# Two blocks on eight cores: input projection, S5 recurrence and the second block's modulations in one stage

## The chip, the cores and the metric

One Trainium2 chip, all eight cores. Every core computes the whole first block and its own 256 rows of the second block's last stages. The metric is the time of one execution on the device in microseconds, on the slowest core.

## What is computed

The part of the reference that the change touches: the first block's norm, input projection, S5 mixer, short convolution, and the modulation vectors of the second block.

```python
def first_block(x, ...):                       # x: 1 x 2048 x 1024, one layer
    proj = einsum('bld,dc->blc', rmsnorm(h, norm_gain[l]), w_in[l])      # 1024 -> 3072 columns
    u_ssm, z_ssm, h_conv, b_conv, c_conv, z_conv = ...                   # 512 columns each
    y_ssm = s5_mixer(u_ssm, ...) * silu(z_ssm)       # 32 groups of 16 inputs, 64 complex states, a scan over the rows
    y_conv = short_conv_mixer(h_conv, b_conv, c_conv, conv_w[l]) * silu(z_conv)   # b * conv3(c * h)
    h = h + einsum('blc,cd->bld', concatenate([y_ssm, y_conv]), w_out[l])
    return rmsnorm(h, final_norm_gain)

def second_block(x, c, ctx, c_ctx, w_ada, b_ada, ...):
    mx = silu(c) @ w_ada[l] + b_ada[l]               # 1024 -> 6144, and the same for c_ctx
    ...
```

## The kernel before

The program is a row of stages. Each stage is a block with a program per engine and ends at a barrier of all engines; buffers of a stage (prefix fc, s5w, s5s, s5y) are given up there, those with prefix m or y1 live on. fp32 products are made as three fp32r products of rounded (hi) and remaining (lo) parts, by `three_products` (L113): the hi part is rounded by ScalarE, the lo part is the difference, made by VectorE or GpSimd (`minus_hi`, L119).

*First stage, `first_columns` (L139).* The input projection, transposed: 24 weight tiles of 128 columns, each times the 2048 rows of x in four blocks of 512. One weight tile by one block is a unit: 24 matmuls of 512 columns into one of six PSUM banks. The 16 units of U go first, block by block, while x is loaded, normalised (`factors`, `norm`, `rest`) and split; then GATE, and then H, C, B, Z for each of four tiles of the convolution, each weight tile over all four blocks. All of x, hi and lo, stays in SBUF. ScalarE takes U, GATE, H and Z out of the banks (L330, L333, L338, L344), VectorE takes C and B and computes the convolution (L430 to L440). SyncE loads weights two tiles ahead (L213); GpSimd stores u (s_uc), silu of the gate (s_z1) and the convolution's result (s_y1).

*Second stage, `s5_weights_and_conv_output` (L496).* Two things beside each other. VectorE makes the discretised S5 parameters: powers of a step (`complex_product`, small instructions), input ways w and output ways q (2048 and 2304 elements each). TensorE transposes w (L819) and multiplies q with the input matrix to kernels (L829), which go through DRAM (s_kernels) to a Toeplitz matrix. And TensorE multiplies the convolution's result with half of w_out, in 16 tiles of 128 rows (`project`, 24 matmuls each), ten before the S5 work and six behind it; ScalarE loads and rounds a tile's columns (`load_columns` L582, `columns_hi` L598), GpSimd makes their lo part and adds the rows of x (L641, L651).

*Third stage, `s5_scan_and_modulations` (L847).* 64 matmuls make the inputs of the states for each chunk of 8 rows (L961). Then the recurrence over 256 chunks runs in three parts, 15 steps within blocks of 16, 15 between blocks, 15 carried back (`times`, `add`; L905 to L913), on 11 of 16 pairs of groups by VectorE and on 5 by GpSimd. Beside it TensorE makes the modulations: c and c_ctx (two columns) times w_ada, 96 matmuls of 512 columns (L970), and at the end VectorE adds the bias (L994).

*Fourth stage, `s5_outputs` (L997).* The S5 outputs from states, ways, Toeplitz matrix and u. It is followed by the gate, the other half of w_out, and the second block.

## Time and profile before

| | us |
|---|---|
| three runs | 1924.22, 1924.67, 1991.27; median 1924.67 |
| profiled execution, span of its slowest core (core 0) | 1921.8 |
| spans of its eight cores | 1902.0 to 1921.8 |
| first stage, to the next stage's first instruction | 568.5 |
| second stage | 568.5 to 738.5 |
| third stage | 738.5 to 884.1 |

The profiled execution has no time of its own beside its span; the median of the runs is 2.9 us above the span. The profile comes from core 0. A row of the timeline gives start and length of an instruction (merged where they follow on each other, with xN), and in brackets the idle time before it and who ended it. A matmul's recorded length holds its way through the array, so consecutive ones overlap; the distance of starts is its cost. fp32 matmuls leave two records each. A DMA share over 1 means that more transfers were under way than the engines could work on.

### The profile page before, as it was taken

What the parts mean: (1) busy time and instruction counts of PE and PEld (TensorE: products, weight loads), DVE (VectorE), ACT (ScalarE), POOL (GpSimd) and SP (SyncE); (2) the same over time, 40 slices, a digit from 0 to 9 for tenths busy, and PEclk for the clock granted to TensorE, in tenths of its full rate; (3) what the DMA queues carried; (4) which work ended last, traced back from release to release, by engine and by line L of the source; (5) the groups of instructions that cost most, each with busy time, mean ns of one, the idle gap of its engine ahead of it and who ended that gap; (6) DMA issues with size and microseconds to landing.
All of it is one profiled execution on the core that took longest, in us unless ns stands there. A gap on an engine that the chain in (4) does not pass through costs nothing. (4 is left out here: it accounts for less than half of the span.)

```text
span 1921.8 us, 21165 instructions; the slowest of 8 cores (1902.0 to 1921.8 us)
## 1 busy us (share of the span) xinstructions
PE 1632.0 (85%) x8369; PEld 1333.2 (69%) x8369; DVE 1040.2 (54%) x1441; ACT 546.2 (28%) x804; POOL 407.2 (21%) x530
## 2 busy tenths in 40 slices
PE   5999999999967877774799679899999675669997
PEld 5788888888855663114778568688888565559996
DVE  4610032221208815996565377689999546745554
ACT  4521101011003112003444245233333243244442
POOL 0111000000004734996100144211111144200000
PEclk9999999999988998986899879999999887779999
DMA  7741101110019984740343544212222293236552
GB/s 241 219 104 66 61 28 39 39 28 33 0 47 219 206 147 154 237 174 2 119 149 110 168 143 135 67 62 88 75 96 89 76 256 90 67 131 219 179 186 97
DMA packets 128523, 223.18 MB, mean 116 GB/s; under 512 B 27636, under 2 KB 73892, under 8 KB 127140
## 3 DMA queue, kind: packets, MB, share of 16 engines
q1 hardware_dynamic: 101608, 154.18, 27.5%
q0 software_dynamic: 15488, 52.96, 7.8%
q10 hardware_dynamic: 11328, 14.68, 3.3%
q8 instruction: 67, 1.10, 0.2%
q14 instruction: 32, 0.26, 0.1%
HBM read 177.25 MB, written 44.54 MB: 115 GB/s over the span
## 5 line engine op out<-in xcount | busy, mean ns | idle before, releaser
L113 PE MATMUL fc_ps<-fc_x_hi,fc_w_hi 128*128 128x512 f32 (+1 forms) x800 | 306.6, 383 | 2.5 <-DVE fc_x_lo L119 2.5
L113 PE MATMUL fc_ps<-fc_x_hi,fc_w_lo 128*128 128x512 f32 (+1 forms) x800 | 305.7, 382 | 0.0
L113 PE MATMUL fc_ps<-fc_x_lo,fc_w_hi 128*128 128x512 f32 (+1 forms) x800 | 305.7, 382 | 0.0
L1930 DVE SCALAR_TENSOR_TENSOR mc_acc<-mc_ps,mc_taps,mc_acc 128x488 f32<-128x488 f32 (+2 forms) x324 | 216.6, 669 | 16.5 <-DVEq L1935 6.9
L113 PE MATMUL mc_ps<-m_h_hi,mc_w_hi 128*128 128x512 f32 (+1 forms) x480 | 171.6, 358 | 11.8 <-DVE mc_w_lo L119 6.1
L113 PEld LDWEIGHTS fc_ps<-fc_x_hi,fc_w_hi 128*128 128x128 f32 x800 | 151.8, 190 | 31.5 <-issue 2.8
L113 PEld LDWEIGHTS fc_ps<-fc_x_hi,fc_w_lo 128*128 128x128 f32 x800 | 151.6, 189 | 28.9
L113 PEld LDWEIGHTS fc_ps<-fc_x_lo,fc_w_hi 128*128 128x128 f32 x800 | 151.8, 190 | 28.6
L113 PE MATMUL mc_ps<-m_h_lo,mc_w_hi 128*128 128x512 f32 (+1 forms) x480 | 170.6, 355 | 0.0
L113 PE MATMUL mc_ps<-m_h_hi,mc_w_lo 128*128 128x512 f32 (+1 forms) x480 | 170.5, 355 | 0.0
L119 DVE TENSOR_TENSOR fc_w_lo<-fc_wt,fc_w_hi 128x1024 fp32r<-128x1024 f32 x24 | 29.3, 1225 | 174.0 <-ACT fc_w_hi L316 173.9
L113 PEld LDWEIGHTS mc_ps<-m_h_hi,mc_w_hi 128*128 128x128 f32 x480 | 91.2, 190 | 26.1 <-issue 6.7
L113 PE MATMUL ff_psg<-ff_h_hi,ff_wg_hi 128*128 128x256 f32 x352 | 101.0, 287 | 4.3 <-DVE ff_h_lo L119 4.3
L113 PE MATMUL ff_psg<-ff_h_lo,ff_wg_hi 128*128 128x256 f32 x352 | 100.8, 286 | 0.0
L113 PE MATMUL ff_psg<-ff_h_hi,ff_wg_lo 128*128 128x256 f32 x352 | 100.8, 286 | 0.0
L113 PEld LDWEIGHTS mc_ps<-m_h_lo,mc_w_hi 128*128 128x128 f32 x480 | 91.2, 190 | 12.9 <-issue 0.2
L113 PEld LDWEIGHTS mc_ps<-m_h_hi,mc_w_lo 128*128 128x128 f32 x480 | 91.1, 190 | 12.6
L970 PE MATMUL s5s_psm<-y_yt,s5s_cc 128*2 128x512 f32 x192 | 87.1, 611 | 12.6 <-DMA y_yt<-in_w_ada_dram 12.2
L113 PE MATMUL s5w_pso<-s5w_wo_hi,s5w_yc_hi 128*128 128x512 f32 x128 | 57.4, 448 | 45.9 <-POOL s5w_yc_lo L641 25.4
L1983 POOL DMA_DIRECT2D s_xbc<-mc_acc x54 | 29.3, 542 | 244.5 <-ACT mc_acc L1798 236.4
L482 POOL DMA_DIRECT2D s_y<-fc_place x16 | 8.6, 540 | 340.3 <-DVE fc_place L440 340.3
L1798 ACT ACTIVATE mc_acc<-mc_acc 128x512 f32<-128x512 f32 (+1 forms) x54 | 31.1, 576 | 165.0 <-DVE mc_acc L1930 165.0
(396 smaller groups left out, 3442.8 us busy)
## 6 DMA issues: line engine op xcount, KB each, us to landing
y_yt<-in_w_ada_dram SPq DMA_DIRECT2D x12, 2048.0 KB, 9.5
fc_wt<-in_w_mix_dram SPq DMA_DIRECT2D x24, 512.0 KB, 4.1
ff_wg<-in_w_gate_dram SPq DMA_DIRECT2D x22, 512.0 KB, 5.6
ff_wg<-in_w_up_dram SPq DMA_DIRECT2D x22, 512.0 KB, 6.4
ff_wd<-in_w_down_dram SPq DMA_DIRECT2D x22, 512.0 KB, 4.5
st_xc<-s_xbc SPq DMA_DIRECT2D x17, 640.0 KB, 9.6
m_x_rows<-in_w_mix_dram SPq DMA_DIRECT2D x20, 512.0 KB, 4.0
s_xbc<-mc_acc POOLq DMA_DIRECT2D x40, 256.0 KB, 2.3
```

The lines of the kernel that those rows point to most:

```text
L113: mm = nc.tensor.matmul(to, left[x], right[y], start=(first and p == 0), stop=(last and p == 2))
L119: return nc.vector.tensor_tensor(lo, x, hi.bitcast(F32), ALU.subtract)
L482: pool.dma_start(d["s_y1"][SC + t, :, cols(n)], y[:, cols(n)]).then_inc(y_stored[n], 16)
L970: mm = nc.tensor.matmul(psm[b][:, :], cc[:, k, :], w[:, b, k, :], start=(k == 0), stop=(k == KD - 1))
L1798: nc.scalar.activation(acc[:, s % AR, 0:size], acc[:, s % AR, 0:size], ACT.Silu).then_inc(silu, 1)
L1930: last = nc.vector.scalar_tensor_tensor(out=to[:, :, lo:hi], in0=of[:, :, lo + k - half:hi + k - half], scalar=taps[:, t, k:k + 1], in1=to ...
L1983: pool.dma_start(to, acc[:, s % AR, 0:size]).then_inc(stored[s % AR], 16)
```

## The change

The first three stages become two.

`first_columns_and_scan` holds the projection, the S5 weights, the chunk states, the recurrence and the modulations. The later 80 units are ordered in two halves of 40: first all tiles with blocks 0 and 1, then all with blocks 2 and 3. A group of four tiles (H, C, B, Z of one convolution tile, or the four of the gate) is run for one block and then for the other. The gate's group stands at the end of the first half and at the start of the second, with the same weights; the other 16 tiles' weights are loaded and split twice. x is held for two blocks only, so U runs over blocks 2, 3, 0, 1, and the columns of blocks 2 and 3 are loaded, normalised (with kept factors) and split a second time between units 30 and 45, through the two raw weight buffers (`columns_back`, `norm_back`, `columns_back_hi`, `columns_back_lo`). There are five banks instead of six. Between units stand: transposes behind units 10 to 13 of the 80, kernels behind 15 to 18, chunk states behind 20 to 27, and from unit 30 one of 24 pieces of the modulations behind every second unit (1 MB of w_ada each, four matmuls that write four quarters of one bank's partitions, with 32 stationary columns of which 30 are zero). ScalarE takes all of these out of the banks. VectorE alone runs the recurrence, on all 16 pairs: 4 steps from unit 29, the rest from unit 42. The states lie ordered by step, so that its operands are contiguous.

`conv_output` is what remains of the second stage: the 16 tiles of rows, with three pairs of banks in turn; SyncE loads a piece of the Toeplitz matrix and a piece of u behind each of the first eight tiles. `s5_outputs` reads the states at a stride, in two instructions for the two parts.

```diff
+    PARTS = (H, C, B, Z)
+    ORDER = (2, 3, 0, 1)
+    GROUP, GROUPS = 4, 10
+    KEPT = GROUPS // 2 - 1
+    GATES_AT = KEPT
...
+    RING, WS, RAW, OUTS, ROWS, TURNED = 5, 4, 2, 4, 4, 4
...
+        return 2 * (b // (LATER // 2)) + b % (2 * GROUP) // GROUP
...
+        g = b // (2 * GROUP)
+        return SC + GROUP * (g if g <= KEPT else g - 1) + b % GROUP
...
+        g = (i - SC) // GROUP
+        group = g if g <= KEPT else GROUPS - 2 - g
+        return (GATE, i % GROUP) if group == GATES_AT else (PARTS[i % GROUP], group - (group > GATES_AT))
...
+    weights_after = {last_use[i - WS - RAW] - FIRST: i for i in range(WS + RAW, ITEMS) if not BEFORE_BACK <= i < BEFORE_BACK + RAW}
+    weights_after = {max(b, i - SC - RAW): i for b, i in weights_after.items()} | {40: BEFORE_BACK, 41: BEFORE_BACK + 1}
+    back_after = {30: 0, 31: 1, 35: 2, 36: 3, 37: 4, 38: 5, 39: 6, 40: 7}
...
+    TURN_FROM, KERNELS_FROM, STATES_FROM = FIRST + 10, FIRST + 15, FIRST + 20
+    SCAN_FROM, SCAN_STOP, SCAN_ON = FIRST + 29, FIRST + 33, FIRST + 42
+    MOD_FROM = FIRST + 30
+    ROUNDS, AT_ONCE, M_ = 3, 4, 32
...
+        x_hi, x_lo = m.sb_r("x_hi", P, 2, KD, NB), m.sb_r("x_lo", P, 2, KD, NB)
...
+            def load_uc(u):
+                if u < 2:
+                    sp.wait_ge(k_made, 8)
+                else:
+                    sp.wait_ge(made, 2 * (u - 1))
+                for j in range(T8):
+                    sp.dma_start(uc[j * H1:(j + 1) * H1, u % 2, :, :],
+                                 d["s_uc"][j, 4 * u * H1:4 * (u + 1) * H1, :].rearrange("(g h) c -> h g c", h=H1)).then_inc(uc_in[u % 2], 16)
...
+            def load_ada(i):
+                if i < 2:
+                    sp.wait_ge(made, QP)
+                else:
+                    sp.wait_ge(ada_used, i - 1)
+                k, r = i % KD, i // KD
+                sp.dma_start(ada[:, i % 2, :], d["w_ada_2"][0, k * P:(k + 1) * P, r * WC:(r + 1) * WC]).then_inc(ada_in[i % 2], 16)
...
+            for b in range(LATER):
+                if b in weights_after:
+                    weights(weights_after[b])
+                if b == 18:
+                    for o in range(OUTS):
+                        sp.wait_ge(out_stored[o], 16 * (FIRST // OUTS))
+                    load_uc(0)
+                    load_uc(1)
+                if 20 <= b < 26:
+                    load_uc(b - 18)
+                if b == 27:
+                    load_ada(0)
+                    load_ada(1)
+                if b in back_after:
+                    columns_back(back_after[b])
+                if b >= 30 and b % 2 == 0 and (b - 30) // 2 + 2 < MODS:
+                    load_ada((b - 30) // 2 + 2)
...
+            def modulate(i):
+                r, k = i // KD, i % KD
+                if i == 0:
+                    pe.wait_ge(gated, 1)
+                elif k == 0:
+                    pe.wait_ge(copied, r)
+                pe.wait_ge(ada_in[i % 2], 16 * (i // 2) + 16)
+                for g in range(AT_ONCE):
+                    mm = nc.tensor.matmul(psm[M_ * g:M_ * g + M_, :], both[:, k, :], ada[:, i % 2, g * NB:(g + 1) * NB],
+                                          start=(k == 0), stop=(k == KD - 1))
+                mm.then_inc(ada_used, 1)
...
+                if TURN_FROM <= s < TURN_FROM + 4:
+                    if s == TURN_FROM:
+                        pe.wait_ge(w_ready, 1)
+                    turn_weights(2 * (s - TURN_FROM))
+                    turn_weights(2 * (s - TURN_FROM) + 1)
+                if KERNELS_FROM <= s < KERNELS_FROM + 4:
+                    if s == KERNELS_FROM:
+                        pe.wait_ge(q_ready, 1)
+                    kernels(2 * (s - KERNELS_FROM))
+                    kernels(2 * (s - KERNELS_FROM) + 1)
+                if STATES_FROM <= s < STATES_FROM + 8:
+                    chunk_states(2 * (s - STATES_FROM))
+                    chunk_states(2 * (s - STATES_FROM) + 1)
+                if s >= MOD_FROM and (s - MOD_FROM) % 2 == 0 and (s - MOD_FROM) // 2 < MODS:
+                    modulate((s - MOD_FROM) // 2)
...
+            def norm_back(e):
+                r = BEFORE_BACK + e
+                dve.wait_ge(loaded[r % RAW], 16 * (r // RAW) + 16)
+                dve.wait_ge(factors_kept, 2 * PER)
+                for k in range(KD):
+                    to = wt[:, r % RAW, k, :]
+                    last = nc.vector.scalar_tensor_tensor(out=to, in0=to, scalar=gain[:, k:k + 1],
+                                                          in1=kept_factors[:, e // AGAIN, e % AGAIN * P:(e % AGAIN + 1) * P],
+                                                          op0=ALU.mult, op1=ALU.mult)
+                last.then_inc(renormed, 1)
...
+            def within(k):
+                if k == 1:
+                    dve.wait_ge(kept, QP)
+                    then(nc.vector.memset(st[:, :, :, 0:1], 0.0))
+                times(carry, at_step(k - 1), a8, NSB)
+                tt(at_step(k), at_step(k), carry, ALU.add)
...
+                if SCAN_FROM <= u < SCAN_STOP or u >= SCAN_ON and done < SB - 1:
+                    done += 1
+                    within(done)
+                elif u >= SCAN_ON and done < SB + NSB - 2:
+                    for _i in range(3):
+                        done += 1
+                        between(done - SB + 1)
+                elif u >= SCAN_ON and done < 2 * SB + NSB - 3:
+                    carried(done - (SB + NSB - 2))
+                    done += 1
+                e = u - (FIRST + LATER // 2 - GROUP)
+                if e in (-3, -2):
+                    norm_back(e + 3)
+                if e == -1:
+                    columns_back_lo(0)
+                    columns_back_lo(1)
...
-        first_columns(nc, d, ident, ones)
         with Mem(nc, "y1") as y1:
             yt = y1.sb("yt", P, SSM_W // P, L)
             with Mem(nc, "m1") as m1:
+                q = m1.sb("q", P, 2, QP, T8 + 1, H1)
+                st = m1.sb("st", P, 2, QP, NC8)
+                first_columns_and_scan(nc, d, ident, ones, yt, q, st, d["s_kernels"], d["s_mod"])
                 uc = m1.sb("uc", P, G1, NC8)
-                vw = m1.sb("vw", P, 2, QP, P)
-                q = m1.sb("q", P, 2, QP, T8 + 1, H1)
                 toeplitz = m1.sb("toeplitz", P, G1, P)
-                a8 = m1.sb("a8", P, 2, QP)
-                s5_weights_and_conv_output(nc, d, vw, q, toeplitz, a8, ident, d["s_kernels"], uc, d["s_uc"], yt[:, :, :])
-                st = m1.sb("st", P, 2, QP, NC8)
-                s5_scan_and_modulations(nc, uc, vw, a8, st, d["c_2"][0], d["c_ctx_2"], d["w_ada_2"][0], d["b_ada_2"][0],
-                                        d["s_mod"], yt[:, :, :])
-                s5_outputs(nc, uc, st, q, toeplitz, yt, vw, ident)
+                conv_output(nc, d, toeplitz, ident, d["s_kernels"], uc, d["s_uc"])
+                s5_outputs(nc, uc, st, q, toeplitz, yt, ident)
```

What the change does to the order of instructions, at three places.

TensorE, end of the second stage's S5 work and start of the third stage, before. s5w_pst and s5w_psk are the banks of transposes and kernels, s5s_ps of chunk states, s5s_psm of the modulations.

```order
L113 MATMUL s5w_pso<-s5w_wo_hi,s5w_yc_lo 128x512
L819 MATMUL s5w_pst<-all_ident,y_yt 128x128 x32
L829 MATMUL s5w_psk<-m_q,s5w_bb 16x128 x64
L113 MATMUL s5w_pso<-s5w_wo_hi,s5w_yc_hi 128x512
```

```order
L113 MATMUL s5w_pso<-s5w_wo_hi,s5w_yc_lo 128x512
L89 UNCONDITIONAL_BRANCH
L953 UNCONDITIONAL_BRANCH
L961 MATMUL s5s_ps<-m_uc,m_vw 64x256 x64
L970 MATMUL s5s_psm<-y_yt,s5s_cc 2x512 x96
```

TensorE now, behind unit 10 and behind unit 30 of the 80 (fc_aux: transposes; fc_psm: modulations; m_st holds w for a time).

```order
L113 MATMUL fc_ps<-fc_x_hi,fc_w_lo 128x512
L433 MATMUL fc_aux<-all_ident,m_st 128x128 x8
L113 MATMUL fc_ps<-fc_x_hi,fc_w_hi 128x512
...
L113 MATMUL fc_ps<-fc_x_lo,fc_w_hi 128x512
L113 MATMUL fc_ps<-fc_x_hi,fc_w_lo 128x512
L474 MATMUL fc_psm<-y_yt,fc_both 32x512 x4
L113 MATMUL fc_ps<-fc_x_hi,fc_w_hi 128x512
```

Each of these groups has moved from a place of its own to one between two units of the projection; before, all 32, 64, 64 and 96 stood together.

SyncE, before, the first stage's weight loads, then the third stage's.

```order
L225 DMA fc_place<-in_x_turned_dram 128x2048
L243 DMA fc_taps<-in_conv_w_dram 128x4x1 x3
L213 DMA fc_wt<-in_w_mix_dram 128x1024 x20
...
L879 DMA s5s_bias<-in_b_ada_dram 2x6144
L883 DMA y_yt<-in_w_ada_dram 128x8x512 x12
L885 DMA s_mod<-s5s_row 2x6144
```

SyncE now, where the columns of blocks 2 and 3 come back (fc_wt<-in_x_turned_dram), around unit 40.

```order
L362 DMA y_yt<-in_w_ada_dram 128x2048 x2
L329 DMA fc_wt<-in_x_turned_dram 128x8x128 x2
L362 DMA y_yt<-in_w_ada_dram 128x2048
L329 DMA fc_wt<-in_x_turned_dram 128x8x128 x2
L362 DMA y_yt<-in_w_ada_dram 128x2048
L329 DMA fc_wt<-in_x_turned_dram 128x8x128
L322 DMA fc_wt<-in_w_mix_dram 128x1024
L329 DMA fc_wt<-in_x_turned_dram 128x8x128
L362 DMA y_yt<-in_w_ada_dram 128x2048
L322 DMA fc_wt<-in_w_mix_dram 128x1024
```

Weights, columns and w_ada now share one queue in one order, and the last piece of columns stands behind a weight load.

VectorE, one step of the recurrence before.

```order
L905 TENSOR_TENSOR s5s_t<-m_st,m_a 128x2x176
L906 TENSOR_TENSOR s5s_t<-m_st,m_a 128x2x176
L908 TENSOR_TENSOR s5s_carry<-s5s_t 128x176
L909 TENSOR_TENSOR s5s_carry<-s5s_t 128x176
L913 TENSOR_TENSOR m_st<-m_st,s5s_carry 128x2x176
```

VectorE now, around such a step in the second half (fc_v, fc_y: the convolution; the steps at L891 to L787 are the recurrence's).

```order
L765 COPY fc_v<-fc_tails 128x2
L769 TENSOR_TENSOR fc_v<-fc_ps,fc_y 128x512
L772 TENSOR_SCALAR fc_y<-fc_v,fc_taps 128x512
L774 SCALAR_TENSOR_TENSOR fc_y<-fc_v,fc_taps,fc_y 128x512 x2
L119 TENSOR_TENSOR fc_w_lo<-fc_wt,fc_w_hi 128x1024
L891 TENSOR_TENSOR y_yt<-y_yt,fc_a 128x32x15
L787 TENSOR_TENSOR y_yt<-y_yt,fc_a 128x32x15
L893 TENSOR_TENSOR y_yt<-y_yt 128x16x15
L787 TENSOR_TENSOR y_yt<-y_yt 128x16x15
L787 TENSOR_TENSOR m_st<-m_st,y_yt 128x32x15
```

The recurrence's steps have moved between the convolution and the splits of the weights.

## Rows read from the trace of the kernel before

**Rows 1.** The page, busy us of an engine, share of the span, instructions.
```profile
PE 1632.0 (85%) x8369; PEld 1333.2 (69%) x8369; DVE 1040.2 (54%) x1441; ACT 546.2 (28%) x804; POOL 407.2 (21%) x530
```

**Rows 2.** Windows: length; busy PE, PEld, DVE, ACT, POOL; clock; DMA share; GB/s.
```profile
120.00:360.00 240.00, 240.00 (x1061) 198.79 (x1060) 43.81 (x56) 31.43 (x43) 12.62 (x22) 1.00 0.17 52
568.00:738.00 170.00, 120.87 (x544) 93.55 (x544) 103.26 (x112) 32.11 (x41) 79.41 (x48) 0.85 0.82 179
738.00:884.00 146.00, 103.04 (x320) 25.94 (x320) 120.05 (x259) 17.50 (x30) 119.61 (x248) 0.87 0.53 174
```

**Rows 3.** Tile fc_ps: duration ns min/median/max, first and last start us.
```profile
L113 PE MATMUL fc_ps<-fc_x_hi,fc_w_lo x800: 278/389/628, 25.1 to 559.7; 128*128 128x512 f32 x147, 128*128 128x256 f32 x13
...
L344 ACT ACTIVATE fc_place<-fc_ps x16: 597/598/598, 282.7 to 560.1; 128x512 f32<-128x512 f32 x16
```

**Rows 4.** Timeline: start us, length us; first instructions of the next three stages.
```profile
568.51 0.33 SPq L552 DMA_DIRECT2D s5w_par<-in_ssm_steps_dram  x1
...
738.51 0.41 SPq L878 DMA_DIRECT2D s5s_cc<-in_c_dram  x1
...
884.05 1.80 POOL L1138 MEMSET s5y_q_lo<- 128x2048 f32 x1 [1.23 <-POOLq L92]
```

**Rows 5.** Timeline of TensorE, second and third stage.
```profile
668.36 0.66 PE L819 MATMUL s5w_pst<-all_ident,y_yt 128*128 128x128 f32 x4 [0.18 <-DVEq L772]
668.94 11.48 PE L829 MATMUL s5w_psk<-m_q,s5w_bb 64*16 64x128 f32 x128
680.36 0.50 PE L113 MATMUL s5w_pso<-s5w_wo_hi,s5w_yc_hi 128*128 128x512 f32 x1
...
745.37 10.58 PE L961 MATMUL s5s_ps<-m_uc,m_vw 128*64 128x256 f32 x96 [1.35 <-ACT m_st L980]
756.17 13.89 PE L970 MATMUL s5s_psm<-y_yt,s5s_cc 128*2 128x512 f32 x32 [0.21 <-ACTq L981]
```

**Rows 6.** VectorE: a small and large steps, recurrence, then the convolution.
```profile
596.01 0.18 DVE L672 TENSOR_TENSOR s5w_tmp<-s5w_pw 128x16 f32<-128x16 f32 x1
...
L672 DVE TENSOR_TENSOR s5w_tmp<-s5w_rev,s5w_bb x2: 2291/3317/4343, 617.7 to 625.6; 128x2048 f32<-128x2048 f32 x2
...
L905 DVE TENSOR_TENSOR s5s_t<-m_st,m_a x16: 714/874/893, 756.7 to 824.8; 128x352 f32<-128x352 f32 x15, 128x330 f32<-128x330 f32 x1
...
L905 DVE TENSOR_TENSOR s5s_t<-m_st,s5s_a x15: 195/197/392, 811.2 to 823.9; 128x22 f32<-128x22 f32 x15
...
827.59 0.50 DVE L905 TENSOR_TENSOR s5s_t<-s5s_carry,m_a 128x330 f32<-128x330 f32 x1
...
829.27 0.74 DVE L913 TENSOR_TENSOR m_st<-m_st,s5s_carry 128x330 f32<-128x330 f32 x1
...
239.15 0.69 DVE L430 TENSOR_TENSOR fc_place<-fc_ps,fc_place 128x512 f32<-128x512 f32 x1 [2.64 <-PE fc_ps L113]
...
240.41 1.54 DVE L433 SCALAR_TENSOR_TENSOR fc_place<-fc_place,fc_taps 128x512 f32<-128x512 f32 x2
...
258.36 1.22 DVE L119 TENSOR_TENSOR fc_w_lo<-fc_wt,fc_w_hi 128x1024 fp32r<-128x1024 f32 x1
```

**Rows 7.** Timeline of ScalarE: tiles 1, 10, 11 and 15 rounded.
```profile
586.60 0.61 ACT L598 ACTIVATE s5w_yc_hi<-s5w_yc 128x512 fp32r<-128x512 f32 x1
...
658.08 0.63 ACT L598 ACTIVATE s5w_yc_hi<-s5w_yc 128x512 fp32r<-128x512 f32 x1 [3.95 <-DMA s5w_yc<-s_y]
...
663.85 0.62 ACT L598 ACTIVATE s5w_yc_hi<-s5w_yc 128x512 fp32r<-128x512 f32 x1
...
718.37 0.63 ACT L598 ACTIVATE s5w_yc_hi<-s5w_yc 128x512 fp32r<-128x512 f32 x1 [8.23 <-DMA s5w_yc<-s_y]
```

**Rows 8.** Window 600 to 620; SyncE's queue in 685 to 720; issues 738 to 880.
```profile
600.00:620.00 20.00, 15.14 (x52) 11.23 (x51) 18.80 (x36) 2.68 (x3) 8.04 (x6) 0.83 1.12 205
...
q1 hardware_dynamic: 4299, 2.13, 55.6%
...
y_yt<-in_w_ada_dram SPq DMA_DIRECT2D x12, 2048.0 KB, 9.5
```

More of the change, by code:

```diff
@@ L442, in _, with carried @@
+            def carried(k):
+                now = carry[:, :, :, 0:NSB - 1]
+                times(now, ends[:, :, :, 0:NSB - 1] if k == 0 else now, a8, NSB - 1)
+                tt(at_step(k)[:, :, :, 1:], at_step(k)[:, :, :, 1:], now, ALU.add)
             factors(0)
             dve.wait_ge(vec, 16)
-            for q in range(PIECES):
-                norm(q)
-                if q < 2:
-                    split(2 * q)
-                    split(2 * q + 1)
-                    rest(q)
-                if q + 1 < PIECES:
-                    factors(q + 1)
-                if q >= 2:
-                    rest(q)
@@ new lines, in _ @@
+            for p in range(2, PIECES, 2):
+                norm(p)
+                factors(p + 1)
+                norm(p + 1)
+                if p + 2 < PIECES:
+                    factors(p + 2)
+                rest(p)
+                rest(p + 1)
+                if p == 4:
+                    dve.wait_ge(act_done, 1)
+                    tt(s(X), are, s(DT), ALU.mult)
+                    dve.sem_inc(for_act, 1)
+                    angles()
+                    dve.sem_inc(for_act, 1)
@@ L680, in complex_product @@
[L680 to L693 removed]
+            for k in range(KC2):
```

1069 lines of the change are left out of this document (577 added, 492 removed).

## The prediction

> **What bounds the kernel now.** I read the page first, then the busy time by windows, then the tiles and the timeline of the first 940 us, because the change ends there. The page [rows 1] shows TensorE busy for 85% of the span, so what can be gained lies in the other 15%: the reader is to see that these holes are not spread evenly. The windows [rows 2] give them. From 120 to 360 us TensorE is busy for all of 240 us at the full clock, VectorE for 43.8 and ScalarE for 31.4: the input projection is bound by TensorE alone and the other engines are four fifths idle. From 568 to 738 (S5 weights and the convolution's output rows) TensorE is busy for 120.9 of 170, with a DMA share of 0.82. From 738 to 884 (recurrence and modulations) it is busy for 103 of 146, VectorE and GpSimd for 120 each. So the second stage is bound by transfers and a chain, the third by the recurrence, the first by TensorE. Each stage ends at a barrier.
>
> The marks for the sum: the last matmul of the first stage starts at 559.7 us and its last bank is taken at 560.1; the next stage's first instruction is at 568.51 (8.4 later); the third begins at 738.51, the fourth at 884.05 [rows 3, 4]. The span is 1921.8 us, the median of the runs 1924.67: I add 2.9 us at the end.
>
> **The change, part by part.**
>
> *One unit.* A unit is one weight tile by one block of 512 columns, 24 matmuls. Silu of Z is taken from 282.7 to 560.1, with 51 units between the first and last [rows 3]: 5.44 us a unit, 0.227 a matmul. Both kernels have 96 units (16 for U, 80 later), so this part is the same.
>
> *TensorE's added work in that stage.* All of it now stands between the products of two units, where TensorE has no free time: it costs its full length. (a) 32 transposes: a group of four starts 0.58 us before what follows it, behind a wait of 0.18 for its bank [rows 5]; two groups per gap with both banks free cost 0.6 each, 8 x 0.6 = 4.8. (b) 64 kernel matmuls: 11.5 in one row. (c) 64 chunk-state matmuls. An fp32 matmul leaves two records: 96 records take 10.58, so 64 matmuls take 14.1 [rows 5]. (d) The modulations: 96 fp32 matmuls over 512 columns. 32 records, that is 16 matmuls, take 13.89, 0.868 each [rows 5]; in line, 96 would take 83. In the new code four of them write four different quarters of the partitions of one bank, with 32 columns of weights. The chunk states show two such neighbours side by side: 0.22 for 256 columns, where half of 0.868 is 0.434. If four overlap as those two do, 24 groups x 0.868 = 20.8. I take 24 with entering and leaving; ends 20.8 and 83. Sum 4.8 + 11.5 + 14.1 + 24 = 54.4.
>
> The Trainium skill, "TensorEngine Tiling (Array Packing)", Key Properties, says that changing the tiling mode drains TensorE. A product's record lasts 0.389 [rows 3] where the next starts after 0.227, so a drained tail would be 0.16; 40 insertions with two changes each would be 13 us by that rule. The rows show none: the kernels' row ends at 680.42 and the product behind it starts at 680.36 [rows 5]. The sum goes by these.
>
> *U's part.* The copies of the normalising factors and the later first spread move work on a chain that fills at the start. I walk it with the same durations and get block 1's x ready some 1 us later than now; take +1, ends -4 and +6. Deeper buffers for x speak for the lower end.
>
> *VectorE in the merged stage.* It has to free the banks of C and B and make w_lo. Small steps cost 0.2, the 2048-element ones 2.3 when GpSimd is quiet and up to 4.34 when it is not [rows 6]. Powers, some 55 small steps at 0.21, take about 12, under U's last four units (21.8); input ways 6 x 0.45 + 6 x 2.3 = 17 after the last split; five banks give it about 32. Output ways are two turns of 8 and 10. All hidden. The recurrence: 15 + 15 steps on all 16 pairs. With 330 elements a carried step takes 2.42 (827.59 to 830.01) [rows 6]; for 480 to 512 on VectorE alone, its reads no longer strided, I take 2.9. The convolution adds 2.8 for C (239.15 to 241.95) and 0.69 each for B and Z [rows 6], 4.2 per four units, and a split of 1.22 every two: 1.1 + 0.6 + 2.9 = 4.6 a unit, under 5.44. Hidden; price if not: see the rivals. ScalarE has splits, takes and about 32 copies of 0.6: far from bound.
>
> *Two waits that are new.* First, uc comes in pieces of eight transfers, each piece only when the piece two before it has been used, and behind a weight load that waits for a split. From the issue to the use there are about two units, 11 us; an issue is 0.33 us [rows 4], eight of them 3, plus a landing of 5 or so: I take 4 us in all, ends 0 and 10. Second, the columns of blocks 2 and 3 come back through the two raw weight buffers. The last piece stands behind a weight load that waits for the piece before; its own chain (load some 7, norm 2.4, hi 1.1, lo 1.2) ends half a unit after unit 44 wants it. Take 5, ends 0 and 12. SyncE's queue is behind both, TensorE waits for them.
>
> So the first stage's last bank is taken at 560.1 + 54.4 + 1 + 9 = 624.5 and the next stage begins at 632.9: **+64.4**.
>
> *The convolution's output rows.* Now 170 us (568.5 to 738.5). The pace is set by the columns: ScalarE asks for tile t+2 only after rounding tile t+1, so one load is under way at a time, and the rounding waits for it (3.95 us at 658.08) [rows 7]. The change takes away the S5 work between tiles 10 and 11 (662.9 to 680.4, about 18) and its arithmetic, and puts toeplitz into the same eight tiles as uc. In 600 to 620 the DMA engines' share was 1.12: they were full. Nine tiles are rounded from 586.60 to 658.08, 7.9 each, uc's loads among them; toeplitz's took 55.6% of 35 us, 19.5 in all, 2.4 a tile [rows 7, 8]. Eight tiles at 10.3 = 82. The six after them have no such load: a tile is 24 x 0.227 = 5.4 on TensorE, and the interval to 663.85, after the last of uc, is 5.8 [rows 7]; I take 6.2, so 37. The start to the second rounding is 18.1 now; without b, c, zeros and table loads 15.5. From the last rounding to the next stage 20.1 [rows 4, 7]. Sum 155, ends 135 (tiles at TensorE's pace after the fourth) and 170: **-15**.
>
> *The third stage goes*, 738.5 to 884.05: **-145.5**. *The S5 outputs* read the states at a stride in two halves: two instructions where one was; they stand beside 5.5 us of TensorE a step; +1.5 at the start, ends 0 and 6.
>
> Sum: 64.4 - 15 - 145.5 + 1.5 = -94.6. 1921.8 - 94.6 + 2.9 = **1830 us**. Every other stage is untouched.
>
> **The rivals.** *The output rows keep their length.* For: the columns' load, one at a time, sets their pace and is not changed, and uc and toeplitz now collide. Against: 18 us of S5 work is gone. +15: 1845.
> *VectorE becomes the bound.* The 15 steps of 352 elements now run from 756.7 to 811.2, 3.63 each; grown to 512 a step is 5.3 and a unit 7.0: 1.5 too many over some 28 units, +42: 1872. Against: those have GpSimd beside them and a stride of 16 elements [rows 6].
> *The four quarters don't overlap.* 83 in place of 24: +59, 1889, no change. Against: the chunk states do. The same page of the Trainium skill, Theoretical Speedup, promises up to 4 for 32 columns, which gives the 20.8.
> *SyncE's queue becomes a convoy: slower.* From unit 30 each second unit needs a 1 MB load of the modulations in the same queue as the weights, and each waits for TensorE's last use. Now 2 MB land in 9.5 us [rows 8]. If TensorE waited for each for 6 us, 24 x 6 = 144: 1974. It decides once a load lands over four units, 22 us, after its issue; I see half that.
>
> **How the numbers follow.** As summed 0.66; output rows unchanged 0.15; VectorE 0.08; no overlap 0.06; convoy 0.05. The range takes the unknown ends together: all low (3 less for the modulations, 9 for the waits, 5 for U, 15 of the output rows' 20) 1798, up to 1870, past the second rival; about 2 in 10 is left out. Two per cent, which is about what a measurement of this kernel can tell from no change, is 38 us: the first two cases and most of the third are faster by more: 0.87; same 0.08 (the overlap's and the third's rest); slower 0.05.
>
> **What would show it.** Right: one stage to about 625 with TensorE busy throughout and no mixed stage after it; four L474 matmuls starting together and 0.9 us a group; the output rows at about 10 us, then 6, in some 155; the fourth stage from about 788. Wrong: L474 in steps of 0.43 per record; TensorE waiting for VectorE's banks from unit 42 on; for fc_x_lo at unit 44 by more than 12 us; for the modulations' loads; or output rows over 170.

## The result and the profile after

The changed kernel takes 1877.5 us (median of 5 runs, 1875.0 to 1883.2) against 1924.7 for the kernel before: the ratio is 0.976, 95% interval 0.973 to 0.979. That is 47 us less, half of the 95 forecast, and 7.5 us above the upper end of the range. The profiled execution took 1876.8 us; its slowest core spans 1874.8. In some runs the cores of one die stay at a lower clock and the time is longer; medians below are over all runs of a kernel, ratios over the others alone, and where every run was like that (on the second chip) no ratio is given. For that reason I also give the median over all cores whose mean granted clock was 0.929 or more, called the cores at full clock. This mean is taken over the whole span, so it tells how much clock a core lost, and not where.

The view of the cores comes first, with span and mean granted clock of each.

```profile
core 0: 1834.7 us, clock 0.936
...
core 3: 1844.4 us, clock 0.935
core 4: 1860.6 us, clock 0.921
core 5: 1874.8 us, clock 0.919
```

Six cores end at 1833 to 1844, two neighbours, 4 and 5, at 1861 and 1875. The kernel before had 1902 to 1922. The time is that of the slowest core, so two questions have to be kept apart: why a core at full clock ends where it does, and why cores 4 and 5 end later. The next view is the merged stage by windows (length; busy PE, PEld, DVE, ACT, POOL; clock; DMA share; GB/s), first of core 0, then of core 5.

```profile
100.00:150.00 50.00, 50.00 (x222) 41.41 (x221) 35.28 (x79) 13.63 (x16) 5.03 (x6) 1.00 0.27 74
```

```profile
60.00:100.00 40.00, 39.31 (x158) 32.93 (x159) 25.29 (x57) 22.95 (x28) 7.14 (x8) 0.83 0.58 173
100.00:150.00 50.00, 50.00 (x192) 41.53 (x191) 25.13 (x69) 14.82 (x17) 7.09 (x8) 0.81 0.35 84
150.00:200.00 50.00, 50.00 (x192) 41.49 (x192) 28.18 (x27) 6.41 (x8) 1.12 (x2) 0.81 0.17 53
200.00:250.00 50.00, 50.00 (x244) 41.26 (x242) 22.19 (x24) 11.66 (x18) 1.08 (x2) 0.91 0.19 53
```

Both show TensorE busy all but throughout; only the clock column and the count tell them apart. Core 5 is granted 0.81 of the clock from about 64 to 225 us, and issues 192 matmuls in 50 us where core 0 issues 222. Its timeline gives the pitch of the products (start us, length us):

```profile
150.06 0.43 PE L113 MATMUL fc_ps<-fc_x_hi,fc_w_hi 128*128 128x512 f32 x1
150.32 0.43 PE L113 MATMUL fc_ps<-fc_x_lo,fc_w_hi 128*128 128x512 f32 x1
```

0.2625 us a product (149.80 to 150.59 is three) instead of 0.227. Over 160 us that is 160 x (1 - 0.227 / 0.2625) = 22 us.

Where the merged stage ends is read from the tile fc_ps, as in [rows 3]. The first two rows are core 0, products and last takes; the third is core 5.

```profile
L113 PE MATMUL fc_ps<-fc_x_hi,fc_w_lo x800: 280/389/415, 22.9 to 642.3; 128*128 128x512 f32 x147, 128*128 128x256 f32 x13
...
L599 ACT ACTIVATE fc_sz<-fc_ps x16: 597/598/598, 147.3 to 642.7; 128x512 f32<-128x512 f32 x16
```

```profile
L113 PE MATMUL fc_ps<-fc_x_hi,fc_w_lo x800: 280/389/628, 24.9 to 669.1; 128*128 128x512 f32 x147, 128*128 128x256 f32 x13
```

The forecast was 624.5. The next stages begin, on core 0, at these rows (to be held against [rows 4]):

```profile
654.36 0.33 SPq L1080 DMA_DIRECT2D co_dcol<-in_ssm_d_rows_dram  x1
```

```profile
804.11 3.55 POOL L1358 MEMSET s5y_q_lo<- 128x2048 f32 x2 [5.26 <-POOLq L92]
```

The output rows take 149.8 us (forecast 155), and the S5 outputs begin at 804.1 (forecast 788). On core 5 the same two marks are 681.1 and 838.6.

Two pieces of core 0's timeline show what an insertion costs. The first is a chunk-state insertion, the second a step of the modulations.

```profile
256.69 0.39 PE L113 MATMUL fc_ps<-fc_x_hi,fc_w_lo 128*128 128x512 f32 x1
257.00 3.99 PE L460 MATMUL fc_aux<-y_yt 128*64 128x256 f32 x16
260.92 0.50 PE L113 MATMUL fc_ps<-fc_x_hi,fc_w_hi 128*128 128x512 f32 x1
261.26 0.39 PE L113 MATMUL fc_ps<-fc_x_lo,fc_w_hi 128*128 128x512 f32 x1
```

```profile
344.26 0.39 PE L113 MATMUL fc_ps<-fc_x_hi,fc_w_lo 128*128 128x512 f32 x1
344.58 1.06 PE L474 MATMUL fc_psm<-y_yt,fc_both 128*32 128x512 f32 x8
345.57 0.50 PE L113 MATMUL fc_ps<-fc_x_hi,fc_w_hi 128*128 128x512 f32 x1
345.91 0.39 PE L113 MATMUL fc_ps<-fc_x_lo,fc_w_hi 128*128 128x512 f32 x1
```

How to read an insertion's price: take the start of the last product ahead of it and of the second product behind it, and subtract two usual intervals. For the chunk states 261.26 - 256.69 - 0.45 = 4.12 us; for the modulations 345.91 - 344.26 - 0.45 = 1.20. The start of the record alone is not enough, since the first product behind is also held up (0.34 to the next where 0.227 is usual). Read in this way over the whole stage of core 0:

| insertion | times | us each | sum | forecast |
|---|---|---|---|---|
| transposes, L433 | 4 | 0.89 | 3.6 | 4.8 |
| kernels, L445 | 4 | 3.38 | 13.5 | 11.5 |
| chunk states, L460 | 8 | 4.12 | 33.0 | 14.1 |
| modulations, L474 | 24 | 1.20 | 28.8 | 24 |
| all | | | 78.9 | 54.4 |

Between those, one stall is left, where TensorE waits for the columns that come back (unit 44):

```profile
425.69 0.50 PE L113 MATMUL fc_ps<-fc_x_hi,fc_w_hi 128*128 128x512 f32 x1 [1.73 <-DVE fc_x_lo L119]
```

On core 5 the same stall is longer, and it has a tail:

```profile
450.90 0.50 PE L113 MATMUL fc_ps<-fc_x_hi,fc_w_hi 128*128 128x512 f32 x1 [2.75 <-DVE fc_x_lo L119]
...
452.84 0.63 PE L113 MATMUL fc_ps<-fc_x_lo,fc_w_hi 128*128 128x512 f32 x1
```

From 452.4 to 455.8 us the products start 0.427 us apart where 0.227 is usual, and the granted clock is 0.50 in 453 to 455: TensorE is at the lower of its two levels, 1.2 GHz. Added up over the usual intervals, the stall costs 1.9 us on core 0, where the clock stays up, and 4.5 on core 5.

### The profile page after: what moved, and what is told of

Read it like the earlier page. It is cut to its first block and busy times, and to the rows that moved or that the text cites. A ratio compares the mean times of both kernels' runs of the same rounds, so it can differ in the third digit from the quotient of the medians.

```text
span 1874.8 us, 21211 instructions; the slowest of 8 cores (1833.1 to 1874.8 us)
## 1 busy us (share of the span) xinstructions
PE 1618.8 (86%) x8369; PEld 1340.3 (71%) x8369; DVE 1035.7 (55%) x1537; ACT 581.7 (31%) x862; POOL 301.3 (16%) x321
## 5 line engine op out<-in xcount | busy, mean ns | idle before, releaser
L113 PE MATMUL fc_ps<-fc_x_hi,fc_w_hi 128*128 128x512 f32 (+1 forms) x800 | 321.6, 402 | 21.0 <-DVE fc_x_lo L119 16.6
L113 PE MATMUL fc_ps<-fc_x_lo,fc_w_hi 128*128 128x512 f32 (+1 forms) x800 | 316.0, 395 | 0.0
L113 PE MATMUL fc_ps<-fc_x_hi,fc_w_lo 128*128 128x512 f32 (+1 forms) x800 | 315.9, 395 | 0.0
L113 PEld LDWEIGHTS fc_ps<-fc_x_hi,fc_w_hi 128*128 128x128 f32 x800 | 159.0, 199 | 78.9 <-issue 40.1
L113 PEld LDWEIGHTS fc_ps<-fc_x_hi,fc_w_lo 128*128 128x128 f32 x800 | 158.9, 199 | 30.6
L113 PEld LDWEIGHTS fc_ps<-fc_x_lo,fc_w_hi 128*128 128x128 f32 x800 | 159.1, 199 | 28.6
L113 PE MATMUL co_pso<-co_wo_hi,co_yc_hi 128*128 128x512 f32 x128 | 57.7, 451 | 56.7 <-POOL co_yc_lo L1145 36.1
L119 DVE TENSOR_TENSOR fc_w_lo<-fc_wt,fc_w_hi 128x1024 fp32r<-128x1024 f32 x40 | 48.8, 1224 | 52.4 <-ACT fc_w_hi L563 51.8
L113 PEld LDWEIGHTS co_pso<-co_wo_hi,co_yc_hi 128*128 128x128 f32 x128 | 27.8, 217 | 67.9 <-POOL co_yc_lo L1145 40.8
L113 PEld LDWEIGHTS ff_psg<-ff_h_hi,ff_wg_hi 128*128 128x128 f32 x352 | 68.7, 195 | 5.8 <-issue 4.7
L113 PEld LDWEIGHTS ff_psg<-ff_h_lo,ff_wg_hi 128*128 128x128 f32 x352 | 68.7, 195 | 0.7
```

The source lines that it names most:

```text
L113: mm = nc.tensor.matmul(to, left[x], right[y], start=(first and p == 0), stop=(last and p == 2))
L119: return nc.vector.tensor_tensor(lo, x, hi.bitcast(F32), ALU.subtract)
```

## The experiments

Twelve kernels ran, in three groups of four, each group on another chip. I tell them by question.

**Does the low clock belong to the change?** First the kernel before, unchanged. 

> The kernel before, unchanged, so that the granted clock of each core stands beside each of its runs. In the profile of the changed kernel cores 4 and 5 were granted 0.81 from 61 to 221 us, in the input projection, and ended at 1860.6 and 1874.8, the six others at full clock there and 1833 to 1844. Theory 1, the low stretch comes with the change: in no run of this kernel does a pair of cores stand 25 us or more above the others, and the cores' mean clocks stay between 0.917 and 0.94 with spans of 1900 to 1923. Rival, the stretch is a matter of chance that every kernel has: in one or more runs a pair of cores stands 20 to 30 us above the rest, near 1930 to 1945.

Ratio to the kernel before 1.000 (0.996 to 1.005), median 1946.8 us. Theory 1 fell at once. Its profiled execution, core 2, windows as above:

```profile
100.00:150.00 50.00, 50.00 (x192) 41.63 (x191) 4.97 (x6) 12.60 (x13) 7.16 (x9) 0.81 0.36 89
...
200.00:250.00 50.00, 50.00 (x222) 41.40 (x221) 2.45 (x2) 7.28 (x11) 3.25 (x6) 1.00 0.18 58
```

Three pairs of cores, 2 and 3, 4 and 5, 6 and 7, have this stretch here, in a kernel in which none of the moved work stands beside it (VectorE is busy for 5 us of 50, not 25). The last product of the input projection starts at 561.9 us on core 0 and at 578.8 and 581.5 on cores 2 and 5, 17 to 20 us later. So the low clock can come without the change, and the kernel before pays for it too when it comes. Cores 0 and 1 have a low mean as well (0.916 and 0.919) with full clock in the projection: they are granted 0.81 in 1760 to 1800 us, in work that both kernels share. These traces do not show how often it comes in either kernel. On the first chip each of the changed kernel's five runs had such a pair of cores and the profiled execution of the kernel before had none in the projection; on this chip one of the kernel before's 17 runs beside these kernels had all cores at 0.929 or more, and four of six of the changed kernel with the states in order (below).

Then I asked whether breaks in TensorE's work keep it away.

```diff
+                if s <= FIRST:
+                    pe.wait_ge(act_freed, freed[s - 1])
-                if s >= RING:
+                elif s >= RING:
                     pe.wait_ge(act_freed if by_act[s - RING] else dve_freed, freed[s - RING])
```

> The changed kernel, but in U's part, units 4 to 16, TensorE starts a unit only when the bank of the unit before has been copied: a pause of about 1 us after each 5.4 us, 13 us in all on every core. Theory 4, the low clock is set off by TensorE working without a break from 61 us on: no core falls to 0.81 in 60 to 130; what is then left is +13 on the full-clock cores (near 1848) and the time is lower than the changed kernel's, near 1855 to 1865. Rival, a short break does not matter, or the fall only comes later: a pair at 0.81 still, time near 1885 to 1890.

1913.6 us, ratio to the kernel before 0.982 (0.976 to 0.987). The breaks cost far more than 13 us, since ScalarE reaches some of the takes late (from 60 to 140 us core 0 waits 28.7 us for them, once for 10.2), and they do not help: cores 0 and 1 are granted 0.81 from about 125 us on, later than elsewhere but as long.

```profile
130.00:150.00 20.00, 16.36 (x61) 12.66 (x60) 7.13 (x40) 5.56 (x7) 2.65 (x3) 0.81 0.16 35
...
280.00:300.00 20.00, 20.00 (x121) 15.88 (x120) 2.75 (x6) 3.53 (x6) 0.00 (x0) 0.96 0.13 28
```

The breaks still stood when the clock fell: core 0 waits 1.21 us ahead of a product at 124.33, 132.07 and 139.84 us, and so on to 170.95. So theory 4, that unbroken work sets the low clock off, fell, at least for breaks of this length. The changed kernel itself was run again twice, on two other chips, for theory 1b, that the low clock on pairs of cores is chance. 

> The changed kernel, unchanged, beside the two kernels below. Theory 1b, which replaces theory 1: the granted 0.81 from about 61 us for some 155 us falls on pairs of cores by chance, in any kernel with this input projection. Then the runs here fall into two sorts, with a pair of cores (mean clock near 0.92) and near 1875, or with none (all cores at 0.93 or more) and near 1850. Rival: the changed kernel has a pair in each run, as in its first five.

 

> The changed kernel, unchanged. Theory 1b, the low clock on pairs of cores is chance: cores with a mean clock of 0.929 or more at 1840 to 1846 (median), those below 20 to 35 higher, and 65 to 73 us under the kernel before when like cores are compared. Rival: the first five runs were typical, and the time is again 47 to 50 us under the kernel before with cores of like clock compared.

The first of these took 1891.9 us beside 1959.0 for the kernel before; over the cores at full clock it is 1846.3 (31 cores) against 1912.8 (32): 66.5 us less. Neither of the two sorts of runs that I expected came, since four cores had a mean clock near 0.90 in each; what it gives is the comparison of like cores. The other took 1896.6 us over its seven runs and 1871.5 over the three that the ratio rests on, 0.957 (0.949 to 0.965); its cores at full clock have 1841.8, and those at 0.910 to 0.925 have 1859.2 where such cores of the kernel before have 1931.6: 72.4 less. In the first five runs the cores at full clock of the changed kernel have 1839.5, 73 below the 1912.8. So on cores of like clock the change gives 66 to 73 us, and some 20 to 25 of the missing 48 are not the change's doing, as far as a core's mean clock tells. None of these 15 runs and the first five had all cores at 0.929 or more, so the rival, that the changed kernel always has a pair, is not excluded by them; the run with the states in order speaks against it. What sets the stretch off is not shown by any run.

**What made the chunk states dear?** The operand that streams through TensorE is read as `(b k)` to `k b`, one element in sixteen at a time. In this run it is read as it lies, and ScalarE reorders when it copies the bank.

```diff
-  uc[:, u % 2, 2 * (r % 2) + g, :].rearrange("p (b k) -> p k b", k=SB),
+  uc[:, u % 2, 2 * (r % 2) + g, :],
...
+  by_step = states[r % 2].rearrange("p x (b k) -> p x k b", k=SB)
-  nc.scalar.activation(st[:, :, r, NSB:NC8], states[r % 2][:, :, 0:NC8 - NSB], ACT.Copy)
+  nc.scalar.activation(st[:, :, r, NSB:NC8].rearrange("p x (k b) -> p x k b", b=NSB),
+                       by_step[:, :, 0:SB - 1, :], ACT.Copy)
```

> The changed kernel, with the chunk states' moving operand read in the order in which it lies, and ScalarE putting the columns into the order by step when it copies them out. In the changed kernel's trace 16 records of L460 stand in 3.99 us, 0.249 each, where the kernel before had 0.110 each; the products around them start 4.23 us apart where 0.227 is usual. Theory 2, the stride of the moving operand (16 elements) costs this: 16 records in 1.76 us, eight gaps shorter by 2.2 each, 17 to 18 us less on every core: full-clock cores near 1820, the time near 1860. Rival, the gap is made of the waits for the banks between two pairs of chunk states or of the narrow stationary operand: no change, 1877.

1838.3 us, ratio to the kernel before 0.947 (0.942 to 0.953). Core 0:

```profile
255.51 0.39 PE L113 MATMUL fc_ps<-fc_x_hi,fc_w_lo 128*128 128x512 f32 x1
255.83 1.95 PE L460 MATMUL fc_aux<-y_yt 128*64 128x256 f32 x16
257.70 0.50 PE L113 MATMUL fc_ps<-fc_x_hi,fc_w_hi 128*128 128x512 f32 x1
258.04 0.40 PE L113 MATMUL fc_ps<-fc_x_lo,fc_w_hi 128*128 128x512 f32 x1
```

258.04 - 255.51 - 0.45 = 2.08 us in place of 4.12, eight times: 33.0 falls to 16.6, so 16.4 us, near the 17 to 18 of theory 2. The large copy of ScalarE that now reads the bank at a stride lasts 0.571 us (median) as before, so the reordering costs nothing there. The time fell by more than 17, to below my 1860; in four of its six runs no pair of cores was at the low clock, and those give 1837 to 1839, the two others 1854 and 1859.

**Do four quarters of a bank run side by side, and what does a narrow tile cost?** Three runs changed what L474 multiplies and where it writes, and leave the modulations' numbers out: all four matmuls to the first quarter; one matmul of 32 columns; one of 128 columns.

```diff
-  mm = nc.tensor.matmul(psm[M_ * g:M_ * g + M_, :], both[:, k, :], ada[:, i % 2, g * NB:(g + 1) * NB],
+  mm = nc.tensor.matmul(psm[0:M_, :], both[:, k, :], ada[:, i % 2, g * NB:(g + 1) * NB],
...
-  for g in range(AT_ONCE):
+  for g in range(1):
...
-  both = m.sb("both", P, KD, M_)
+  both = m.sb("both", P, 4, P)
+  mm = nc.tensor.matmul(psm[:, :], both[:, k % 4, :], ada[:, i % 2, g * NB:(g + 1) * NB],
```

> The changed kernel, with the four matmuls of each modulation step all written to the first quarter of the bank and each standing alone (the modulations' numbers are left out by this: only the last product of each bank is kept). Eight records of L474 stand in 1.06 us in the changed kernel. Theory 3, the four quarters run beside each other: in one quarter the eight records take 8 x 0.43 = 3.5 us, 24 gaps longer by 2.4, +58 us: near 1935. Rival, the records' length only says how they are issued and four quarters are worth nothing: no change.

```profile
343.13 0.39 PE L113 MATMUL fc_ps<-fc_x_hi,fc_w_lo 128*128 128x512 f32 x1
343.45 3.62 PE L474 MATMUL fc_psm<-y_yt,fc_both 128*32 128x512 f32 x8
347.00 0.50 PE L113 MATMUL fc_ps<-fc_x_hi,fc_w_hi 128*128 128x512 f32 x1
347.34 0.40 PE L113 MATMUL fc_ps<-fc_x_lo,fc_w_hi 128*128 128x512 f32 x1
```

347.34 - 343.13 - 0.45 = 3.76 us, 2.56 more than with four quarters; 24 times 61 us. The time was 1915.2 (two runs; I had expected 1935 from a changed kernel with a pair at the low clock, and no core had it here), the cores at full clock 1902.0, some 60 above the 1839 to 1846 of the changed kernel. Theory 3 holds: four side by side are worth 61 us.

> The changed kernel with one matmul in place of four at each of the 24 modulation steps, into the first quarter of the bank (so the modulations' numbers are left out). In the changed kernel the product ahead of a step and the product behind it start 1.31 us apart and the next 0.34 later, 1.65 for two intervals that are 0.227 each elsewhere: 1.20 us a step, of which two records of 0.434 are 0.87. Theory 7: the other 0.33 is what entering and leaving a narrow tile costs, and four side by side cost no more than one: 1.20 a step here too, the time unchanged. Rival: the 0.33 is what four matmuls cost over one: 0.87 a step, 8 us less in all.

> As the kernel with one narrow matmul a step, but with 128 columns of weights, so that the one matmul writes all partitions as the products do (the modulations' numbers are left out). Theory 7: with no change of the tile the extra 0.33 is gone, 0.87 a step, 24 x 0.33 = 8 us less than with the narrow one. Rival: the extra comes from changing to fp32 and back, or from the weight load that can't run ahead, and stays at 0.3 whatever the width.

One narrow matmul, then one wide, core 0 of each:

```profile
344.19 0.39 PE L113 MATMUL fc_ps<-fc_x_hi,fc_w_lo 128*128 128x512 f32 x1
344.51 1.05 PE L474 MATMUL fc_psm<-y_yt,fc_both 128*32 128x512 f32 x2
...
345.82 0.39 PE L113 MATMUL fc_ps<-fc_x_lo,fc_w_hi 128*128 128x512 f32 x1
```

```profile
344.42 0.40 PE L113 MATMUL fc_ps<-fc_x_hi,fc_w_lo 128*128 128x512 f32 x1
344.65 1.02 PE L474 MATMUL fc_psm<-y_yt,fc_both 128*128 128x512 f32 x2
...
345.75 0.39 PE L113 MATMUL fc_ps<-fc_x_lo,fc_w_hi 128*128 128x512 f32 x1
```

One narrow matmul costs 1.18 us, four cost 1.20; the wide one costs 0.88, which is the 0.87 of its two records. So the fourfold packing is complete, and 0.30 us of each step is the price of going to a narrow tile and back. It stands in the trace as a wider gap on both sides: 0.32 from the product ahead to the insertion instead of 0.23, and the product behind starts only at its end, where behind the wide one it starts 0.46 after the insertion's start. Over the 24 steps of core 0 it is 7.2 us (28.3 against 21.1). The whole times, 1867.3 and 1862.4 from one run each, do not measure it: the stall for the columns (unit 44) cost 0.9 us in the one and 5.7 in the other.

**What sets the pace of the output rows?** 

> The changed kernel without the loads of toeplitz and uc in the convolution's output rows; VectorE fills both with zeros instead, so the S5 part of the result is left out. The term of the sum for that stage said 8 tiles at 10.2 with these loads beside them, 6 at 6.2 without. Theory 6, the loads are what makes a tile 4 us longer: all tiles at 6.2, the stage 30 us shorter on every core, full-clock cores near 1805. Rival, the columns' own load, one at a time, sets the pace: 5 us or less.

1847.5 us; on the cores at full clock 1801.5 against 1846.3 for the changed kernel on the same chip, 44.8 less. Core 5 of the changed kernel there, then of this one, first to last product of the tile:

```profile
L113 PE MATMUL co_pso<-co_wo_hi,co_yc_hi x128: 387/389/796, 664.9 to 801.4; 128*128 128x512 f32 x128
```

```profile
L113 PE MATMUL co_pso<-co_wo_hi,co_yc_hi x128: 387/389/766, 661.5 to 756.6; 128*128 128x512 f32 x128
```

136.5 us fall to 95.1, 5.9 us a tile; over cores 4 to 7 the fall is 37 to 48, 42 in the mean. So the loads of toeplitz and uc cost 42 us, 5.2 for each of eight tiles, where the forecast had 4, and theory 6's 30 us was too little. Two further runs try to win some of it back, both with the states in order. The first spreads uc's loads:

```diff
-            for j in range(T8):
-                sp.wait_ge(projected, j + 1)
+            for t in range(1, TILES - 2):
+                sp.wait_ge(projected, t)
+                if t <= T8:
+                    at = (T8 - t) * H1
+                    sp.dma_start(toeplitz[(t - 1) * H1:t * H1, :, :], kernel_rows[:, :, at:at + P]).then_inc(t_loaded, 16)
+                for j in range(T8):
+                    if 1 + 12 * j // 7 == t:
+                        sp.dma_start(uc[j * H1:(j + 1) * H1, :, :], uc_in[j, :, :].rearrange("(g h) c -> h g c", h=H1))
```

> The kernel with the states in order, and in the convolution's output rows the eight loads of uc spread over twelve tiles, toeplitz's eight staying one a tile. Theory 5, in that stretch the DMA engines are full (share 1.12 from 670 to 740 us) while tiles 9 to 15 leave them at 0.5 to 0.7, so the same bytes end sooner: tiles 1 to 8 at 8.5 us in place of 10, the rest at 7, in all 3 to 8 us less than the kernel with the states in order (1838 without a pair at the low clock). Rival: the stage is only redistributed, or uc's last load comes too late for the S5 outputs: 0 to 5 us more.

The second also gives the columns four buffers:

```diff
-  yc = m.sb("yc", P, 2, KC2, P)
+  yc = m.sb("yc", P, 4, KC2, P)
...
-                if t >= 2:
-                    act.wait_ge(yc_los, t - 1)
+                if t >= 4:
+                    act.wait_ge(yc_los, t - 3)
...
-                if t + 2 < TILES:
-                    load_columns(t + 2)
+                if t + 4 < TILES:
+                    load_columns(t + 4)
```

> The kernel with the spread loads, and four buffers for the columns in place of two, so that up to three loads of columns are under way. Theory 6 with the DMA engines full: little, 0 to 5 us less. Rival, the one load under way at a time sets the pace by its 7.5 us to landing: tiles fall to 6 to 8 us, 10 to 25 us less than with two buffers.

Core 5 of the two, same row as above:

```profile
L113 PE MATMUL co_pso<-co_wo_hi,co_yc_hi x128: 389/389/796, 651.6 to 780.5; 128*128 128x512 f32 x128
```

```profile
L113 PE MATMUL co_pso<-co_wo_hi,co_yc_hi x128: 387/389/792, 648.3 to 773.5; 128*128 128x512 f32 x128
```

136.5, 128.9 and 125.2 us. The cores at full clock stand at 1823.2 and 1818.8 (changed kernel 1846.3); of the 27.5 us the states' order gives 16.4. Over cores 4 to 7 spreading is worth 1 to 12 us (6.8 in the mean) and the deeper buffers another 3 to 11 (6.4). Theory 5 holds for the stage (3 to 8 us said); the deeper buffers give more than theory 6's 0 to 5 on two cores of four and less than its rival's 10 to 25 on three. So the loads are worth the most, and the single load of columns under way is worth something too. There was room in the second half of the stage: core 0 of the changed kernel has a DMA share of 1.14 from 670 to 740 us and 0.61 from 760 to 800.

```profile
670.00:740.00 70.00, 44.21 (x153) 34.11 (x153) 0.00 (x0) 9.28 (x12) 28.27 (x20) 0.78 1.14 187
760.00:800.00 40.00, 35.03 (x144) 27.73 (x144) 6.55 (x3) 8.08 (x11) 26.78 (x19) 0.96 0.61 210
```

**The better version.** 

> The kernel with the states in order, the spread loads and four buffers for the columns, beside the changed kernel in the same call. On the cores whose mean clock was 0.929 or more it stood at 1818.8 (median) where the changed kernel stood at 1846.3. Expected: 24 to 30 us less than the changed kernel on such cores, and the same for the time when the clocks agree: near 1840 where no pair of cores is at the low clock, 1850 to 1865 where one is. Rival: what the deeper buffers gave was chance, 17 to 20 less, as the states in order alone.

1849.5 us over six runs, 1843.2 over the four that the ratio rests on, 0.943 (0.935 to 0.952), beside 1871.5 and 0.957 (0.949 to 0.965) for the changed kernel on the same chip; on the cores at full clock 1814.7 against 1841.8, 27.1 less. The intervals of the two ratios overlap a little, but 27.1 is what the cores of like clock gave on the other chip too (27.5). I take it that this version beats both kernels.

## Why the prediction was right in direction and wrong in size

The sum was -94.6 and the profiled executions differ by 1874.8 - 1921.8 = -47.0, a miss of 47.6. It comes apart in three pieces, each read between marks of the two traces. Two steps failed: a term of the sum, (c), and a term that the sum did not have, the clock of the slowest core. Had either been right, with all else as measured, the time would have lain inside the range (1877.5 less 18.9 for the first; the six other cores ended by 1844.4 for the second).

*Up to the first product of the S5 outputs with toeplitz, at full clock: 15.2 us.* It starts at 891.5 on core 0 before and 812.1 after, -79.4.

```profile
L1050 PE MATMUL s5y_ps<-m_toeplitz,m_uc x128: 271/275/421, 891.5 to 935.0; 128*128 128x128 f32 x128
```

```profile
L1266 PE MATMUL s5y_ps<-m_toeplitz,m_uc x128: 272/275/421, 812.1 to 855.2; 128*128 128x128 f32 x128
```

- The merged stage ended at 642.7, not 624.5: +18.2. Insertions 24.5 more than priced, waits 7 less, the rest 1. U's part was as forecast: U's last bank is taken at 125.5 where it was taken at 124.9, 0.6 for the 1 of the forecast.
- **The step that failed is (c)**, "64 chunk-state matmuls ... 64 matmuls take 14.1". The rows that I priced it by [rows 5] are matmuls over operands that lie in order; the changed kernel reads them at a stride of 16 elements, which the prediction did not price. Measured 33.0, 18.9 more: the run with the states in order takes away 16.4, and 2.5 are the next step's. The Trainium skill, "SBUF — State Buffer", Door 1: The DMA port swizzle, says that an access costs more each time it goes to another 16-byte line; here every element does, and the trace agrees in the sense: 0.249 us a record in place of 0.110.
- Within this piece a second step failed: I let the rows overrule "changing the tiling mode drains TensorE" (the Trainium skill, "TensorEngine Tiling (Array Packing)", Key Properties). "The rows show none" rested on a record's modelled end against the next start (680.42 and 680.36 in [rows 5]), which can't show it, since the product behind is itself held up. Measured, a narrow step costs 0.30 more than a wide one. The chunk states in order cost 2.08 where 16 records of 0.110 are 1.76, so 0.32 there; the kernels 3.38 where a quarter of the 11.5 is 2.88. My 24 for the modulations had 3.2 for it; 28.8 were measured. The drain by that rule was 13 us; by these numbers it is 24 x 0.30 + 8 x 0.32 + 4 x 0.5 = 11.8.
- Waits: forecast 9, measured 1.9 on core 0 and 4.5 on core 5 (2.75 us of it idle, the rest at the lower clock behind it), all of it for the columns that come back; uc never kept TensorE waiting. From the last bank to the next stage 11.7 us passed, not 8.4: +3.3.
- Output rows: 149.8 for 155, -5.3. By the forecast's own marks, ScalarE's rounding of the tiles' columns, it was 10.7 us to the second rounding for 15.5, 85.8 for eight tiles with loads for 82, 35.3 for six without for 37, and 18.0 to the next stage for 20.1. So the tiles with loads were dearer than forecast and the other parts cheaper, and that the total comes this near is in part luck. The S5 outputs' start: 8.0 for 7.5, where I had 1.5 more: -1.0.

So 18.2 + 3.3 - 5.3 - 1.0 = 15.2.

*From there to the end: -7.7 on core 0* (1022.6 against 1030.3). Over the eight cores this part lasts 1017 to 1030 us before and 1017 to 1028 after, 1023 in the mean of both, so the change gives nothing there and the 7.7 is chance. So is part of the first piece: core 1, at full clock too, reaches the first product with toeplitz only at 825.4.

*Core 5 against core 0: 40.1 us* (1874.8 - 1834.7). 26.8 are there when the output rows begin (681.1 against 654.4): 22 by the low clock of 64 to 225 us, 3 by the longer wait for the columns, 2 that I have not placed. The output rows add 7.6 (157.4 against 149.8, at a granted clock of 0.80 for core 5 from 700 to 800 and 0.86 for core 0), what comes after 5.7; of these 13 us no run shows the cause. My sum took the span of the slowest core before, whose clock was full throughout the input projection, as what the next execution would also start from. That was no step of the working, and it should have been one: the sum has nothing for it, and 22 us of this stage alone were measured.

15.2 - 7.7 + 40.1 = 47.6.

The rivals: VectorE did not become the bound (TensorE's only wait in the merged stage behind U's part is the one for x's columns); the four quarters do overlap; SyncE's queue was no convoy; the output rows did not keep their 170. Each was rightly given little. None of them contained what happened, an instruction that costs more in its new form, and a clock that differs among cores. The change's mechanism, the third stage gone and TensorE busy through the merged one, came as told; the merged stage ended 18 us later than its sign said.

## What to carry to other kernels

Where an instruction moves and its operand's pattern changes on the way, price the new pattern: here a stride of 16 elements on TensorE's streaming operand took a record from 0.110 to 0.249 us, and the copy out of the bank took the reordering over for nothing. Price an insertion into a busy TensorE from the products on both sides of it, and group insertions of narrow tiles, since each trip to a narrow tile and back cost 0.3 us here, with one matmul of 32 columns in it or four side by side. When the time is that of the slowest of eight cores, look at the granted clock of every core before a difference is put down to code, look in which stretch it is low, and compare cores of like clock.

## What the runs showed of the hardware that I had not expected

A pair of neighbouring cores (4 and 5; in other runs 0 and 1, 2 and 3, 6 and 7) is granted 0.81 of the clock for some 130 to 160 us of dense work and then gets the full clock back with TensorE as busy as before: 64 to 225 us in the changed kernel, 65 to about 193 or 227 in the kernel before, about 125 to 284 with the breaks. It is not the only form: in the changed kernel's trace on the second chip cores 0 to 3, a whole die, have it in pieces (core 0 at 0.81 from 164 to 172 and 180 to 188 us and at full clock between), 0.93 in the mean of 60 to 200 us. The Trainium skill, "TensorE: Matmul & The Clock Gate", Seeing it yourself, names this level, 13/16, as a limit on a whole die that is held while the load lasts. The level agrees; in the traces a whole die shows it on the second chip alone, and that it takes a pair and ends under load does not agree. Where it lasts that long it costs 17 to 22 us in this stage, in whichever kernel.

An fp32 matmul of 512 columns in a tile of 32 columns costs 1.18 us inserted, four of them in four quarters 1.20, in one quarter 3.76; one of 128 columns costs 0.88.

A stop of 2.75 us (core 5, unit 44) was followed by 3.4 us at the lower of TensorE's two levels, one of 3.85 us (core 0 with one wide matmul) likewise, one of 1.73 us (core 0) was not.

ScalarE's copy of 480 columns of each partition out of PSUM lasted 0.571 us both in order and at a stride of 16 elements.
